# Block sums one plain item earlier, and the last plain item's rest behind two output copies

**Profile.** How to read it: one execution, slowest core, us unless ns; L and a number is a source line. 1 busy time by engine, 2 the same in 40 slices (tenths; PEclk the granted TensorE clock), 3 DMA queues, 4 the chain that set the end, 5 groups by cost and what they waited for, 6 DMA issues and landing times.

```text
span 2659.3 us, 37380 instructions
## 1 busy us (share of the span) xinstructions
PE 2600.5 (98%) x14188; PEld 2424.2 (91%) x14188; DVE 1590.8 (60%) x2914; ACT 1045.4 (39%) x1732; POOL 1860.3 (70%) x964
## 2 busy tenths in 40 slices
PE   8999999999999999999999999999999999999998
PEld 8899999899979899999898999998899798999997
DVE  5745545679867545554765545547766577455455
ACT  4333433444343333343442433344344343334333
POOL 2779999668442979999548899984211337799995
PEclk9999999999999999999999999999999999999999
DMA  3222322322312222232321222342001222223223
GB/s 122 80 79 80 104 72 96 119 90 100 122 56 96 71 77 82 89 95 96 135 95 56 90 85 76 100 143 75 17 17 33 72 80 80 77 82 104 72 88 127
DMA packets 66562, 227.83 MB, mean 86 GB/s; under 512 B 8528, under 2 KB 12112, under 8 KB 66384
## 3 DMA queue, kind: packets, MB, share of 16 engines
q1 hardware_dynamic: 58992, 202.73, 23.4%
q10 hardware_dynamic: 7392, 22.71, 2.3%
HBM read 210.39 MB, written 12.58 MB: 84 GB/s over the span
## 4 chain that ended last, share of the span: by engine, by line
PE 86%; DVE 8%; issue 2%; POOL 2%; ACT 1%; DMA 0%; SPq 0%; DVEq 0%; POOLq 0%; ACTq 0%
PE ps L1236 28%; PE ps L1238 28%; PE ps L1237 28%; POOL pacc L1223 1%; DVE y L2120 1%; DVE x L2131 1%; POOL w_lo L1164 1%; PE ps L1383 1%; PE ps L1397 1%; PE ps L1540 1%; DVE y L2137 1%; DVE pair L1919 1%; PE ps L1244 0%; DVE xn L2184 0%; SPq L1038 0%
## 5 line engine op out<-in xcount | busy, mean ns | idle before, releaser
L1164 POOL TENSOR_TENSOR w_lo<-w_stage,w_hi 128x1024 fp32r<-128x1024 f32 (+1 forms) x503 | 1141.6, 2298 | 410.9 <-ACT w_hi L1606 401.6
L1236 PE MATMUL ps<-xn,w_hi 128*128 128x384 f32 x1920 | 644.3, 336 | 6.1 <-DVE y L2096 3.9
L1237 PE MATMUL ps<-xn,w_hi 128*128 128x384 f32 x1920 | 642.4, 335 | 0.0
L1238 PE MATMUL ps<-xn,w_lo 128*128 128x384 f32 x1920 | 641.9, 334 | 0.0
L1606 ACT ACTIVATE w_hi<-w_stage 128x1024 fp32r<-128x1024 f32 (+1 forms) x503 | 484.2, 990 | 372.0 <-POOL w_stage L1175 146.8
L1236 PEld LDWEIGHTS ps<-xn,w_hi 128*128 128x128 f32 x1920 | 360.7, 188 | 10.3 <-issue 9.7
L1237 PEld LDWEIGHTS ps<-xn,w_hi 128*128 128x128 f32 x1920 | 360.6, 188 | 0.7
L1238 PEld LDWEIGHTS ps<-xn,w_lo 128*128 128x128 f32 x1920 | 360.6, 188 | 0.0
L1236 PE MATMUL ps<-sum,w_hi 128*128 128x384 f32 x864 | 289.0, 335 | 6.0 <-POOL w_lo L1164 6.0
L1237 PE MATMUL ps<-sum,w_hi 128*128 128x384 f32 x864 | 288.9, 334 | 0.0
L1238 PE MATMUL ps<-sum,w_lo 128*128 128x384 f32 x864 | 288.9, 334 | 0.0
(11 more groups left out here) (268 smaller groups left out, 4968.8 us busy)
## 6 DMA issues: line engine op xcount, KB each, us to landing
w_stage<-weights SPq DMA_DIRECT2D x343, 512.0 KB, 3.6
x_kept<-x ACTq DMA_DIRECT2D x18, 512.0 KB, 2.6
x<-x_kept ACTq DMA_DIRECT2D x18, 512.0 KB, 7.7
g_pre<-rows SPq DMA_DIRECT2D x7, 512.0 KB, 4.7
spread_w<-spread_in SPq DMA_DIRECT2D x6, 576.0 KB, 5.7
late_spread_w<-spread_in SPq DMA_DIRECT2D x6, 576.0 KB, 6.1
x<-x_in SPq DMA_DIRECT2D x6, 512.0 KB, 8.2
g_post<-rows SPq DMA_DIRECT2D x6, 512.0 KB, 4.5
```

The costliest lines, as they stand in the source:

```text
L1164: pool.tensor_tensor(w_lo[:, s, 0:n], w_stage[:, s, 0:n], w_hi[:, s, 0:n].bitcast(F32), ALU.subtract).then_inc(w_split, 1)
L1236: pe.matmul(out, a[0], m[0], start=start, stop=False, skip_group_check=chained)
L1237: pe.matmul(out, a[0], m[1], start=False, stop=False, skip_group_check=chained)
L1238: return pe.matmul(out, a[1], m[0], start=False, stop=stop, skip_group_check=chained)
```

**Starting point.**

| what | value |
| --- | --- |
| time, median of 3 runs | 2661.62 us (2660.93 to 2662.38) |
| the profiled execution's own time | 2661.06 us |
| its span | 2659.3 us |
| granted TensorE clock | 0.996 of full speed |
| TensorE busy | 2600.5 us, 98% of the span |
| VectorE busy | 1590.8 us, 60% |
| ScalarE busy | 1045.4 us, 39% |
| GpSimd busy | 1860.3 us, 70% |
| GpSimd L1172, 128x512 weight sum, mean | 1.359 us (72 of them) |
| GpSimd L1164, weight remainder, mean | 2.298 us (503 of them) |

**Computes.**

```python
def swiglu(x, w_gate, w_up, w_down):
    return (jax.nn.silu(x @ w_gate) * (x @ w_up)) @ w_down

def encoder_layer(x, ffn1, mix_pre_g, mixer_fn, mixer_params, mix_post_g, ffn2):
    pre1, wg1, wu1, wd1, post1 = ffn1
    x = x + FFN_RESIDUAL_WEIGHT * rms_norm(swiglu(rms_norm(x, pre1), wg1, wu1, wd1), post1)
    x = x + rms_norm(mixer_fn(rms_norm(x, mix_pre_g), *mixer_params), mix_post_g)
    pre2, wg2, wu2, wd2, post2 = ffn2
    x = x + FFN_RESIDUAL_WEIGHT * rms_norm(swiglu(rms_norm(x, pre2), wg2, wu2, wd2), post2)
    return x
```

**Change tried.** Two things. The sum steps are spread anew: steps 0 to 2 stand behind plain item 1, step 3 in the middle of item 3, steps 4 to 6 behind item 3, 7 to 10 behind item 4, 11 behind item 5, 12 behind item 6, and only step 13 behind the third product of the first `mixes`, where step 11 stood. And `take` of the last plain item (chunk 3, half 1) is divided: three of its VectorE instructions, the remainders of S2 and S1 and a difference into a PSUM bank, become `take_rest`; for chunk 3 it stands in the plan behind the output of the first product's second tile, for chunk 1 it is called at the old place.

```diff
--- before.py
+++ after.py
@@ -226,8 +226,8 @@
 SUM_STEPS = [(1, "h"), (1, "l"), (1, "s"), (3, "h"), (3, "l"), (3, "s"), (2, "h"), (1, "p"), (2, "s"), (3, "p"),
              (4, "h"), (2, "p"), (4, "s"), (4, "p")]
 
-SUMS_BEHIND = {2: (0,), 3: (2, 3, 4), 4: (5, 6, 7, 8), 5: (9,), 6: (10,)}
-SUMS_BEHIND_MIX = {(2, 2): (11,), (4, 1): (12,), (5, 2): (13,)}
+SUMS_BEHIND = {1: (0, 1, 2), 3: (4, 5, 6), 4: (7, 8, 9, 10), 5: (11,), 6: (12,)}
+SUMS_BEHIND_MIX = {(2, 2): (13,)}
 SUMS_READY = {i: SUM_STEPS.index((i, "p")) + 1 for i in range(1, 5)}
 
 
@@ -386,6 +386,8 @@
                 s.add(1.37, "mix", b, n, i, t, d)
                 if t == 2:
                     s.free(u, "out", d + 1)
+                if n == 0 and (i, t) == (0, 1):
+                    s.add(0, "take_rest", b, PLAIN - 1, 1, s.q[b, PLAIN - 1, 1])
                 for part in MIX_SUMS_BEHIND.get((i, t), ()):
                     if n > 0 or part in (4, 5):
                         s.add(0, "mix_sum", b, c0 + 2, part)
@@ -546,7 +548,7 @@
             if SUBS[b] == "conv" and i == 1:
                 middle = [("turn", b, 4), ("up_middle", b, c, half, s.q[b, c, half]), ("turn", b, 5)]
             if SUBS[b] == "ffn" and i == 3:
-                middle = [("turn", b, 5)] + [("spill", b, 5)] * (b > 0) + [("block_sum", b, 1)]
+                middle = [("turn", b, 5)] + [("spill", b, 5)] * (b > 0) + [("block_sum", b, 3)]
             up(b, c, half, middle)
             s.add(0, "take" if SUBS[b] == "ffn" else "glu", b, c, half, s.q[b, c, half])
             if i == 0 and b > 0:
@@ -1938,7 +1940,6 @@
 
             def take(b, c, half, q):
                 f, e, up_ps, p11 = FFNS.index(b), c // 2, ps[:, 2 * (q % 2) + 1, 0:HALF], ps[:, 6, 0:HALF]
-                hi = 7 * mix_no(b, c) + 2 * e
                 dve.wait_ge(act_done, q + 1)
                 dve.tensor_tensor(up_ps, act_out[:, q % 2, 0:HALF], up_ps, ALU.mult).then_inc(prod_done, 1)
                 if half == 0:
@@ -1956,13 +1957,19 @@
                     dve.tensor_tensor(mix["A22"][:, 1, e, :], up_ps, mix["A22"][:, 0, e, :].bitcast(F32), ALU.subtract)
                     dve.wait_ge(up_done, q)
                     dve.tensor_tensor(up_ps, up_ps, raw_s3[:, e, :], ALU.subtract).then_inc(first_raw, 1)
-                    dve.wait_ge(mix_hi, hi + 1)
-                    dve.tensor_tensor(mix["S2"][:, 1, e, :], up_ps, mix["S2"][:, 0, e, :].bitcast(F32), ALU.subtract
-                                      ).then_inc(mix_lo, 1)
-                    dve.wait_ge(mix_hi, hi + 2)
-                    dve.tensor_tensor(mix["S1"][:, 1, e, :], p11, mix["S1"][:, 0, e, :].bitcast(F32), ALU.subtract
-                                      ).then_inc(mix_lo, 1)
-                    dve.tensor_tensor(ps[:, 4 + e, 0:HALF], raw_a12[e], up_ps, ALU.subtract).then_inc(up_done, 1)
+                    if c < PLAIN - 1:
+                        take_rest(b, c, half, q)
+
+            def take_rest(b, c, half, q):
+                e, up_ps, p11 = c // 2, ps[:, 2 * (q % 2) + 1, 0:HALF], ps[:, 6, 0:HALF]
+                hi = 7 * mix_no(b, c) + 2 * e
+                dve.wait_ge(mix_hi, hi + 1)
+                dve.tensor_tensor(mix["S2"][:, 1, e, :], up_ps, mix["S2"][:, 0, e, :].bitcast(F32), ALU.subtract
+                                  ).then_inc(mix_lo, 1)
+                dve.wait_ge(mix_hi, hi + 2)
+                dve.tensor_tensor(mix["S1"][:, 1, e, :], p11, mix["S1"][:, 0, e, :].bitcast(F32), ALU.subtract
+                                  ).then_inc(mix_lo, 1)
+                dve.tensor_tensor(ps[:, 4 + e, 0:HALF], raw_a12[e], up_ps, ALU.subtract).then_inc(up_done, 1)
 
             def mixed_low(b, c, o):
 
@@ -2401,6 +2408,8 @@
                     waited[1] = True
                 if kind == "take":
                     take(*at)
+                elif kind == "take_rest":
+                    take_rest(*at)
                 elif kind == "pair":
                     winograd(*at)
                 elif kind == "block_sum":
```

**Effect.** The kernel now needs 0.6% more time.

The changed kernel took 2677.5 us (median of 5 runs, 2675.68 to 2678.48) against 2660.93 us before (5 runs, 2660.03 to 2662.38) on the same chip: ratio 1.006, 95% interval 1.0046 to 1.0075. It is slower by 16.6 us. The profiled execution took 2675.68 us with a span of 2673.9 us.

A forecast was written before the change was run, and what follows sets the result against it. With TensorE busy 98% of the span, only its waits could be won: about 3.0 us a part, 4 x 3.0 = 12 us, giving 2650 us, 8 times in 10 between 2644 and 2658.

The forecast's parts named there:

- The forecast gain behind the openings: Around the first mixes of each feed-forward part: shorter TensorE waits, about 3.0 us a part, 12 us in four parts.
- the first output copy comes before TensorE asks for it: At the second product: the divided item lets the copy go about 2 us sooner, against a wait of 1.7 to 1.9 us.
- the copy wait at the first pair: In three of four parts: about 1.3 us behind the last sum step, gone once steps 12 and 13 leave the later mixes.
- GpSimd comes 3.0 us sooner in each part: Around the first mixes: two sum steps fewer beside GpSimd's instructions give back 3.0 us of stretching; a third overlap stays.
- The weight wait: At the first pair's second product: TensorE's wait for GpSimd's weight remainder, 1.5 us a part, forecast to remain.
- 4 x 3.0 = 12 us: The whole forecast gain: about 3.0 us in each of the four feed-forward parts.
- the new place of the sum steps costs little: Behind plain item 1: three steps of 1.75 us fill VectorE's 5.3 us idle, with GpSimd mostly idle in the opening.
- The way to a slower time that was named: In item 3: step 3 holds VectorE, delaying later items about 3 us in three parts; about 2669 us, slower 0.05.

**Why the prediction was wrong.**

The main cause, shown by two runs: the third of the sum steps that the change puts early completes S1, and it has a companion on ScalarE which rounds S1. ScalarE works in order. The companion now stands ahead of the rounding of the last weight column, and waits 6.2 to 6.6 us for VectorE, most of it for three sum steps of 1.7 to 1.8 us each. The column's `hi` comes at 49.9 us instead of 41.8 in the first part, GpSimd's `lo` after it, and TensorE, which has work only up to that column, waits 4.5 to 4.7 us in each of the four openings, and for 3.0 to 5.0 us after each such wait its granted clock is 0.50 to 0.51 of full speed. With ScalarE's companion alone moved behind the next item, the kernel took 2649.97 us instead of 2677.5; with the first three sum steps alone moved early in the old kernel, it took 2688.75 us instead of 2661.15. Both put the price at about 27.5 us: 18.3 us of waits, and about 7.8 us of slower matmuls (an estimate: half of the 15.6 us that TensorE ran at half clock behind these waits). The forecast gain behind the openings came, some 11 us, so that the kernel ended 16.6 us slower.

ScalarE's order fits the Trainium skill's page Perfetto Trace Analysis (Per-engine timelines, Tensor Engine Instruction), which says that unlike TensorE the execution queues of ScalarE, VectorE and GpSimd are strictly first in, first out. The 8 us by which the weight column came later agree.

Point by point:

- That the first output copy comes before TensorE asks for it: right. The copy wait of 1.7 to 1.9 us at the second product became 0.2.
- That the copy wait at the first pair goes with the last two sum steps: right, none is left in the changed kernel.
- That GpSimd comes 3.0 us sooner in each part, since its instructions stretch by 1.5 us where a sum step of VectorE runs beside them: right. 2.83 us became 1.31, and four weight remainders 8.35 us instead of 9.84. The weight wait left behind is 1.0 to 1.1 us a part, not 1.5.
- That this is worth 4 x 3.0 = 12 us: right for the stretch behind the openings. TensorE's waits for copies and weight remainders there fell from 11.1 + 6.0 = 17.1 to 0.6 + 4.2 = 4.8 us, and with ScalarE's companion moved the kernel was 11.2 us faster than before.
- That the new place of the sum steps costs little: this is the step that failed. It was put at nothing and cost about 27.5 us. It was argued from VectorE's idle time, 5.3 us, which the three steps do fill, and from GpSimd's, but not from ScalarE, on which one of the three steps has a second half, ahead of other work.
- The way to a slower time that was named, the wait of the fourth sum step for the copy of x to memory (priced at 3 us in three parts and about 2669 us; on 2661.6 us that adds up to 2670.6), did appear in small: VectorE waited 1.85 us for it in the last part. No wait of TensorE followed from it.
- The division of the last plain item was counted as one of the causes of the gain. No gain of it can be measured: alone it took 2663.84 us against 2661.15 (ratio 1.0009, interval 1.0 to 1.0018), and the kernel with ScalarE's companion moved took 2648.03 us without the division and 2649.97 with it, with overlapping intervals. With the division alone a copy wait of 2.3 us stood at the first pair (at most 1.4 before), and behind it TensorE ran at 0.50 of full speed in three of the four parts. The sum counted a wait as its length and left the clock out; with ScalarE's companion moved that did no harm, since TensorE was busy as long as before (2601.3 against 2600.5 us).

The profiled executions account for their own difference. Between the spans of the changed kernel and of the one with the companion moved (2673.9 and 2649.5 us) lie 24.4 us: 18.0 of time without work (66.2 against 48.2) and 6.4 of busy time of TensorE (2607.7 against 2601.3; less than the estimate of 7.8, since the other kernel ran at half clock from 1856.13 to 1859.5 us, behind a wait of 1.85 us that was not followed by it in the changed one). The 27.5 us are the distance of the medians; the profiled execution was the fastest of the one kernel and the slowest of the other. What stays open is what decides whether the clock falls at a wait of about 2 us. The four executions of the kernel with the companion moved had a mean granted clock of 0.996 to 0.999 and lie 3.4 us apart, more than the 2 us between it and the kernel without the division.

**What to carry to other kernels.**

A step that is moved in a plan moves on every engine that has a part in it; look at each of these engines for what stands behind the part, and not only at the engine with the idle time. An early part that waits holds up everything behind it in its engine's order, here a weight column that had nothing to do with the sum. When several waits of TensorE follow each other, taking one away pays only if what ends the next comes sooner too: the division of the item alone won nothing, the sum steps taken away from beside GpSimd's work and the later copies won 13 us.

**What the runs showed of the hardware.**

A 128x1536 float32 sum step of VectorE and a GpSimd instruction with two operands in SBUF slow each other. GpSimd's 128x512 sum took 2.80 to 2.83 us instead of 1.28 to 1.31, its 128x1024 remainder 3.90 instead of 2.36; VectorE's step took 2.13 to 3.54 us beside GpSimd in the last part of the changed kernel, and 1.76 in the opening without it. The Trainium skill's page SBUF — State Buffer (SBUF: two separate sides) says that the two engines share a port pair as an exclusive lock, taken by a VectorE operation with two SBUF inputs against a GpSimd operation that reads SBUF, and that the other blocks fully. The times agree with a wait of one for the other.

A wait of TensorE of 4.5 to 4.7 us cost more than its length: afterwards it ran at 0.50 to 0.51 of full speed for 3.0 to 5.0 us. In the last part the clock fell in the wait itself: from 2186 to 2191 us, in which TensorE was busy for 0.75 us, the granted clock was 0.86 on average. In the kernel with ScalarE's companion moved, with no such wait there, the granted clock from 48 to 60 us was 1.00.

Shorter waits were followed by the same in places. In the kernel before, a wait of 1.89 us for an output copy was followed by 3.4 us at 0.50 (879.12 to 882.50 us), while behind a wait of 1.69 us for the same copy in the last part the clock was 1.00 (2225 to 2229 us). No run shows what makes the difference.
